# Attention steps of the prompt kernel issued in pairs on the tensor engine

**Trace summary.** The page is one execution under the profiler, slowest core; times in us unless marked ns, Lnnn a source line. Parts: engine busy times, 40 slices in busy tenths (PEclk is TensorE's granted clock), DMA queues, the critical chain, the costliest instruction groups (busy, mean ns, idle before and its releaser), DMA issues.

```text
span 4698.0 us, 74638 instructions; the slowest of 8 cores (4657.9 to 4698.0 us)
## 1 busy us (share of the span) xinstructions
PE 4113.5 (88%) x23204; PEld 1636.2 (35%) x23204; DVE 1554.0 (33%) x2571; ACT 1757.6 (37%) x2723; POOL 1840.1 (39%) x2660
## 2 busy tenths in 40 slices
PE   2206899999999999999679789999999999999978
PEld 0102343434333242433334344343433334243233
DVE  0302435242424242232332442534342424223232
ACT  0002324343544536456021232434353453635610
POOL 1102244353443525345144434444344452533524
PEclk8557899999999999999869799999999999999989
DMA  9997544444435261441754754444443526144143
GB/s 161 137 138 119 163 146 153 153 144 137 142 101 169 64 215 46 140 122 57 185 130 129 245 185 153 153 148 140 147 133 117 162 73 197 48 143 116 55 135 126
DMA packets 556194, 637.09 MB, mean 136 GB/s; under 512 B 42120, under 2 KB 494728, under 8 KB 555820
## 3 DMA queue, kind: packets, MB, share of 16 engines
q1 hardware_dynamic: 488656, 550.16, 38.8%
q0 software_dynamic: 38384, 44.06, 7.8%
q10 hardware_dynamic: 28784, 38.09, 2.4%
HBM read 602.37 MB, written 97.01 MB: 149 GB/s over the span
## 4 chain that ended last, share of the span: by engine, by line
PE 75%; DMA 10%; ACT 4%; SPq 3%; issue 3%; DVE 2%; POOL 2%; POOLq 0%; ACTq 0%; DVEq 0%
PE ps L503 73%; DMA wring<-win_b 4%; DMA wring<-wout_b 3%; SPq L1251 2%; PE ps L585 1%; ACT h0r L741 1%; DMA wring<-w_ada 1%; POOL xraw L1202 1%; SPq L1239 1%; DMA wring<-w_adaf 1%; DMA wring<-wdn_b 1%; POOL xraw L1107 1%; ACT qT L815 1%; DMA tmpr<-modd 1%; ACT hT L754 0%
## 5 line engine op out<-in xcount | busy, mean ns | idle before, releaser
L503 PE MATMUL ps<-hT,wring 128*128 128x512 bf16 (+1 forms) x6528 | 1596.5, 374 | 275.8 <-DMA wring<-win_b 226.9
L776 ACT ACTIVATE xpr<-ps 128x1024 bf16<-128x1024 f32 (+4 forms) x1284 | 1119.5, 875 | 866.1 <-PE ps L503 863.3
L503 PE MATMUL ps<-wring,u 128*128 128x512 bf16 x4160 | 915.8, 382 | 13.7 <-DMA wring<-wdn_b 13.3
L503 PEld LDWEIGHTS ps<-hT,wring 128*128 128x128 bf16 x6528 | 540.0, 99 | 1011.0 <-issue 555.4
L907 DVE TENSOR_SCALAR tmpr<-ps 128x512 bf16<-128x512 f32 (+1 forms) x544 | 358.0, 659 | 1305.1 <-PE ps L503 1301.6
L1185 POOL TENSOR_TENSOR u<-tmpr 128x512 bf16<-128x512 bf16 (+1 forms) x544 | 556.2, 1024 | 444.1 <-DVE tmpr L907 428.7
L1115 POOL TENSOR_TENSOR Vs<-rawV,kfac 128x128 bf16<-128x128 bf16 x1284 | 520.5, 414 | 411.8 <-PE ps L503 410.8
L503 PEld LDWEIGHTS ps<-wring,u 128*128 128x128 bf16 x4160 | 404.7, 98 | 503.9 <-issue 28.7
L503 PE MATMUL ps<-xpr,Vs 128*64 128x512 bf16 (+4 forms) x2568 | 482.2, 372 | 14.1 <-POOL xpr L1126 6.4
L1107 POOL TENSOR_TENSOR xraw<-xraw,tmpr 128x512 f32<-128x512 f32 x130 | 162.7, 1282 | 837.5 <-DVE tmpr L859 837.3
L503 PE MATMUL ps<-qT,rawK 64*128 64x512 bf16 (+4 forms) x2568 | 457.9, 354 | 26.3 <-DVE mTr L1095 13.6
(11 more groups left out here) (109 smaller groups left out, 2585.1 us busy)
## 6 DMA issues: line engine op xcount, KB each, us to landing
wring<-wup_b SPq DMA_DIRECT2D x136, 1024.0 KB, 5.5
wring<-wdn_b SPq DMA_DIRECT2D x136, 1024.0 KB, 5.6
wring<-win_b SPq DMA_DIRECT2D x102, 1024.0 KB, 7.4
wring<-wout_b SPq DMA_DIRECT2D x34, 1024.0 KB, 13.3
xpr<-xp SPq DMA_DIRECT2D x64, 512.0 KB, 5.9
xpr<-xp SPq DMA_DIRECT2D x128, 256.0 KB, 6.4
yp<-xraw SPq DMA_DIRECT2D x64, 512.0 KB, 4.7
kp<-u ACTq DMA_DIRECT2D x64, 256.0 KB, 6.8
```

Source lines behind the costliest of these rows:

```text
L503: return e.matmul(out, lhsT=lhsT, rhs=rhs, start=start, stop=stop, skip_group_check=True)
L776: e.activation(Pr[0:TWk, a % 4, :, c0:W], psum[0:TWk, b:b + 2, c0:W], AF.Exp, scale=ATT_SCALE).then_inc(s_P, 1)
```

**Starting point.**

| what | value |
|---|---|
| time, median of 3 runs | 4698.0 us |
| time of the profiled execution | 4699.55 us |
| span of the profiled execution, slowest core (core 5) | 4698.0 us |
| spans of the 8 cores | 4657.9 to 4698.0 us |
| mean granted TensorE clock, by core | 0.932 to 0.938 |
| busy: PE / PEld / DVE / ACT / POOL | 88% / 35% / 33% / 37% / 39% |
| chain that ended last, PE / DMA / ACT | 75% / 10% / 4% |

**Task.**

```python
# prompt: S = 4096, 8 heads of 64, D_MODEL = 1024, D_FF = 4096; F = cumsum(logf) per head
s = einsum('bqhd,bkhd->bhqk', q, k) * ATT_SCALE
s = s + F_q - F_k
s = where(kpos <= qpos, s, -inf)
o = einsum('bqhk,bkhd->bqhd', softmax(s), v)
...
h = modulate(rmsnorm(x, g2), sh2, sc2)
x = x + gt2 * (square(relu(h @ w_up)) @ w_down)
```

**Patch.** The order list is rebuilt in rounds of two steps. Round t issues the scores of steps 2t and 2t+1, then the up matmuls due for both, then values and sums of steps 2t-2 and 2t-1. The number of up matmuls in the body is spread evenly over the rounds, and the extra ones at the start of a head pair (PAIR_FILL) and at the first diagonal tile (OFF_FILL) stay. The four transposes of group B come two after the scores of round 1 and two after those of round 2. Matmuls, banks, rings and the code of each item are as before.

```diff
-LOOK = 3
@@ phase1_order
-        n = len(A.steps)
+        rounds = len(A.steps) // 2
         even = max(0, m - 3 * PAIR_FILL - (4 * OFF_FILL if A.j0 else 0))
         spent = 0
-        for s in range(n + LOOK):
-            if s < n:
-                items.append(("qk", s))
-            b = s - LOOK
-            want = 0
-            if b >= 2:
+        for t in range(rounds + 1):
+            if t < rounds:
+                items += [("qk", 2 * t), ("qk", 2 * t + 1)]
+            if t in (1, 2):
+                items += trans[2 * t - 2:2 * t]
+            for b in (2 * t - 2, 2 * t - 1) if t > 0 else ():
                 hl, j = A.steps[b]
-                quota = (b - 1) * even // (n - 2)
-                want = quota - spent
-                spent = quota
-                if j == 0 and hl > 0:
-                    want += PAIR_FILL
-                if j == A.j0 and A.j0:
-                    want += OFF_FILL
-            elif b == -1:
-                items += trans[0:2]
-            for _ in range(min(want, m - done)):
-                items.append(("up", done))
-                done += 1
-            if b >= 0:
+                want = 0
+                if t > 2:
+                    if b % 2 == 0:
+                        quota = (t - 2) * even // (rounds - 2)
+                        want = quota - spent
+                        spent = quota
+                    if j == 0 and hl > 0:
+                        want += PAIR_FILL
+                    if j == A.j0 and A.j0:
+                        want += OFF_FILL
+                for _ in range(min(want, m - done)):
+                    items.append(("up", done))
+                    done += 1
                 items.append(("pv", b))
-            if b in (0, 1):
-                items += trans[2 + b:3 + b]
```

**Outcome.** New time over old: 0.976, so faster.

The kernel takes 4584.93 us against 4697.24 us before (medians of all executions), a ratio of 0.976 with a 95% interval of 0.9738 to 0.9782. The execution profiled took 4578.66 us; its slowest core (core 4) spans 4577.1 us.

A forecast was written before the change was run, and what follows sets the result against it. PE was taken to bound the kernel in attention. Savings of about 63 us per sequence, twice that 126 us, plus some 10 us from sample rounds, less a few for the diagonal, gave 4570 us, range 4510 to 4660 us.

The forecast's parts named there:

- The saving per round: PE in attention: about 0.09 us for each of three shape changes, paid once per two-step round, saves 0.27 us per round.
- Its condition: The 0.27 us per round holds if two score pairs follow each other as closely as values and sums, 0.24 us.
- The floor set by ScalarE: Second scores of the next round wait for two exponentials, ending at 2.63 us; no round under about 2.4 us.
- the longest groups: Last groups of a sequence meet the floor; the 64 rounds at the low end keep 0.12 us each.
- The short groups: 120 rounds of shorter groups per sequence, not meeting the ScalarE floor, keep the full 0.27 us each.
- a few: Loss in us, taken off the forecast saving, for shorter lookahead on the diagonal.
- The sample group: The 66 narrow sample rounds could give some 10 us more.
- The rival it named: Two-step lookahead stalls PE 0.4 us or more in each of 576 prompt rounds, about 4800 us; chance of slower 0.05.

**Why the prediction was right, and where its terms were off.**

The prediction said 4570 us, 2.7% faster; measured were 4584.93 us, 2.4% faster. The main cause of the gain: TensorE changes the shape of its matmuls half as often. Each time it goes from scores (64 rows deep) to up projection (128x128), to values and sums (64 columns) and back to scores, the first weight load of the new shape is not hidden behind the running matmul, and the matmul starts 0.31 to 0.32 us after the one before and not 0.21 to 0.24 us. Pairing the steps cut such changes in the 16 prompt groups from 3403 to 1687, and the attention phases of these groups from 1976 to 1865 us, which is most of the 121 us by which the spans of the slowest cores differ. The changes were put back with everything else kept: one up matmul between the values of the two steps cost 91 us in these phases, one between the scores of the two steps 63 us, and both together 175 us, 64 us more than before. The kernels took 1.0008, 0.9966 and (one execution, 4817.47 us) about 1.02 of the time before; 27, 44 and 48 us of what they lost against the change lie outside this count, in the sample group, where the granted clock was lower too. Counting the waits that went away, that is 0.084 to 0.096 us for a change of shape. With a lookahead of two steps but no pairing the kernel was 0.9% slower (11 us in the prompt groups, 28 us in the sample group), so the lookahead gave nothing. The price is that of the shape: with scores made 128 rows deep in the kernel before, the up matmul followed them after 0.22 us, not 0.32 us, while the two other changes stayed at 0.31 us.

**The saving per round.** The prediction read 0.09 us per change and 0.27 us per round off four gaps of the timeline. The runs gave 0.084 to 0.096 us, so 0.25 to 0.29 us for three; in the one round read off the timeline it was 0.33 us. That step held. Its condition, that two pairs of scores or two runs of values and sums follow each other as closely as values and sums of one step do, held too: 0.21 us between the sums of one step and the values of the next.

**The floor set by ScalarE.** The prediction had the second scores of a round wait for the second exponential of the round before, until 2.63 us after that round's first scores, and made of it a floor: no round under about 2.4 us, so that the longest groups would keep 0.12 us per round. The wait exists, but the floor does not. PE waited 23.2 us for exponentials after, 9.2 us before. From the kernel after, a round of 2.06 us and the start of the next:

```profile
2047.57 0.60 PE L501 MATMUL ps<-qT,rawK 64*128 64x512 bf16 x4
2048.06 4.00 ACT L774 ACTIVATE xpr<-ps 128x1024 bf16<-128x1024 f32 x4 [2.54 <-PE ps L501]
2049.63 0.39 PE L501 MATMUL ps<-qT,rawK 64*128 64x512 bf16 x2
2050.25 0.39 PE L501 MATMUL ps<-qT,rawK 64*128 64x512 bf16 x2 [0.23 <-ACT xpr L774]
```

The second scores start 2.68 us after the first scores of the round before, close to the 2.63 us forecast. The two terms behind it were off in opposite ways: two exponentials back to back take 1.94 us, as in this line of the same trace, and not twice 1.02 us, and PE goes on some 0.25 us after they end, not 0.1 us.

```profile
1005.18 1.94 ACT L774 ACTIVATE xpr<-ps 128x1024 bf16<-128x1024 f32 x2 [5.28 <-PE ps L501]
```

But only the second scores wait. A short round ends before the wait and hands it on to the next round, which is longer by it, so that the one after that need not wait. In each of the two groups with 32 key tiles 28 of the 54 rounds with one to three up matmuls were shorter than 2.4 us, and the mean was 2.38 us. These groups saved 21.5 us in 128 rounds, 0.17 us per round, and the groups with 24 to 32 tiles together 70 us where the prediction had 62 us.

**The short groups.** Here the prediction was too high: it gave all 240 rounds of groups with 4 to 20 key tiles 0.27 us, 65 us, and they saved 44 us. The missing term is waits on the diagonal, which it had called "a few" us for all. In short groups a larger share of steps is diagonal. PE's waits inside the prompt phases grew from 68 to 114 us, and the largest part was for the ReLUs of the up projection, 38.6 us against 11.6 us: in a round of two, VectorE has two decay multiplications in its queue (1.54 us) ahead of the ReLU that frees the up projection's bank. With one of them moved behind the ReLUs that wait fell to 14.9 us and the kernel took 28 us less, 4555.82 us; the groups with 4 to 20 key tiles then took 66 us less than before (medians of the cores), about what the prediction gave them. The two groups with 4 key tiles, diagonal steps only, became slower, by 3.2 us each. The second came back with the decay moved (39 us). The first, which has no up projection to fill in, did not (30.4 us): PE waits there for scaled values that POOL makes behind its masks, three times in the phase as in this line, where before it had waited three times 2.8 us for POOL:

```profile
448.55 0.64 PE L501 MATMUL ps<-xpr,Vs 128*64 128x512 bf16 x2 [3.33 <-POOL Vs L1113]
```

**The sample group.** The prediction gave it about 10 us, and it took 11.5 us less. The number came out, but not by shapes alone: the granted clock in that stretch was 0.83 before and 0.92 after on the profiled cores (over all cores 0.83 to 0.86 and 0.84 to 0.93), and over the orders of work that were run the stretch is longer where the clock is lower (155.6 us at 0.60). At like clocks some 7 us remain: two cores of the kernel after had 0.84 and took 117 us, the cores of before took 123 to 125 us at 0.83 to 0.86. So more than half of it is not the clock, by this estimate; why the clock differs stays open.

**The sum.** In the prompt groups about 1716 changes at 0.09 us are 154 us; 46 us of new waits leave 108 us, and 111 us were measured. The forecast of 4570 us was 15 us too low, less than the saving that VectorE's order held back. That it came so close is in part luck: the long groups gave 8 us more than forecast and the short ones 21 us less. The rival it named, a shorter lookahead that stalls PE by 0.4 us or more in every round and makes the kernel slower, did not come true: all new waits in the prompt groups are 46 us in 576 rounds, 0.08 us per round.

**What to carry to other kernels.**

Where PE is full and matmuls of different tiling alternate, read the distance between starts at each change of shape against that within a run: here 0.31 us against 0.22 us, some 2.4% of the kernel for 1900 changes saved, 1700 of them in the prompt groups. Run equal shapes together as far as the buffers allow, and then look at what the other in-order engines got in their queues by it: two items in a row ahead of the one that frees a bank cost a quarter as much as the regrouping gave, and moving one of them brought it back.

**What the runs showed of the hardware that was not expected.**

- A weight load that brings another tiling starts only 0.01 us before its matmul, one of the same tiling 0.21 us before it; it costs the same 0.09 to 0.10 us whether rows (64 to 128) or columns (128 to 64) or both change.
- Two exponentials of 128x1024 from PSUM take 1.94 us back to back and 1.02 us each alone.
- In the sample group, with 16-column matmuls between wide ones, the order of the same matmuls went with a granted clock between 0.60 and 0.92 and a length between 155.6 and 112.8 us.
